# Front with x by halves, vectors copied between the last two roundings, and the retention's final state ahead of the first scores

**Profiler page.** How to read it: one execution, slowest core, us unless ns; L and a number is a source line. 1 busy time by engine, 2 the same in 40 slices (tenths; PEclk the granted TensorE clock), 3 DMA queues, 4 the chain that set the end, 5 groups by cost and what they waited for, 6 DMA issues and landing times.

```text
span 1122.8 us, 11729 instructions; the slowest of 8 cores (1114.6 to 1122.8 us)
## 1 busy us (share of the span) xinstructions
PE 1039.6 (93%) x4797; PEld 679.5 (61%) x4797; DVE 618.7 (55%) x649; ACT 447.3 (40%) x456; POOL 22.1 (2%) x36
## 2 busy tenths in 40 slices
PE   3889899999999999997999799989999999978995
PEld 2546457866667766686887347756655665545663
DVE  1332122332222522355443567389999999989986
ACT  2222112112222221237224531157776776646773
POOL 0000000000000000000000200000000000000000
PEclk9799899999999999998999865699999999989998
DMA  9989976367785278463223724589999999999970
GB/s 268 336 276 331 293 252 232 113 228 287 289 290 210 75 299 294 169 177 122 104 84 103 264 112 150 184 279 323 327 345 328 344 337 335 325 342 308 339 280 11
DMA packets 42088, 274.14 MB, mean 244 GB/s; under 512 B 6300, under 2 KB 7004, under 8 KB 10804
## 3 DMA queue, kind: packets, MB, share of 16 engines
q1 hardware_dynamic: 39796, 260.76, 68.1%
q0 software_dynamic: 2240, 12.63, 3.5%
HBM read 271.93 MB, written 1.44 MB: 243 GB/s over the span
## 4 chain that ended last, share of the span: by engine, by line
PE 77%; DVE 9%; DMA 5%; ACT 4%; issue 2%; SPq 1%; DVEq 0%; ACTq 0%
PE ps L792 63%; PE ps L816 6%; DMA ada_w<-w_ada 5%; DVE w_lo L1585 3%; ACT w_hi L1251 2%; PE ps L1080 1%; PE ps L1155 1%; PE ps L1104 1%; PE ps L1108 1%; PE ps L831 1%; DVE x L2000 1%; DVE stats L2001 1%; PE ps L1121 1%; PE ps L1036 1%; PE ps L1130 0%
## 5 line engine op out<-in xcount | busy, mean ns | idle before, releaser
L1585 DVE TENSOR_TENSOR w_lo<-raw,w_hi 128x2048 fp32r<-128x2048 f32 x162 | 370.3, 2291 | 264.3 <-ACT w_hi L1251 263.6
L1251 ACT ACTIVATE w_hi<-raw 128x2048 fp32r<-128x2048 f32 x166 | 317.4, 1913 | 303.0 <-PE ps L792 271.2
L792 PE MATMUL ps<-w_hi,h_hi 128*68 128x512 f32 (+1 forms) x416 | 164.9, 396 | 7.5 <-DVE w_lo L1585 6.6
L792 PE MATMUL ps<-w_hi,h_lo 128*68 128x512 f32 (+1 forms) x416 | 163.8, 394 | 0.0
L792 PE MATMUL ps<-w_lo,h_hi 128*68 128x512 f32 (+1 forms) x416 | 163.4, 393 | 0.0
L792 PE MATMUL ps<-h_hi,w_hi 128*128 128x512 f32 x376 | 156.3, 416 | 0.0
L792 PE MATMUL ps<-h_hi,w_lo 128*128 128x512 f32 x376 | 147.7, 393 | 0.0
L792 PE MATMUL ps<-h_lo,w_hi 128*128 128x512 f32 x376 | 147.6, 393 | 0.0
L792 PEld LDWEIGHTS ps<-h_hi,w_hi 128*128 128x128 f32 x376 | 71.3, 190 | 70.8 <-issue 58.1
L816 PE MATMUL ps<-ada_w,cond_act 128*32 128x512 f32 x576 | 82.4, 649 | 28.1 <-DMA ada_w<-w_ada 28.1
L792 PEld LDWEIGHTS ps<-w_hi,h_hi 128*68 128x68 f32 (+1 forms) x416 | 62.6, 151 | 38.8 <-DVE w_lo L1585 7.3
(11 more groups left out here) (303 smaller groups left out, 989.3 us busy)
## 6 DMA issues: line engine op xcount, KB each, us to landing
raw<-w_all SPq DMA_DIRECT2D x166, 1024.0 KB, 13.6
ada_w<-w_ada SPq DMA_DIRECT2D x72, 1024.0 KB, 9.2
x<-x_in SPq DMA_DIRECT2D x4, 512.0 KB, 10.6
ada_bias<-b_ada SPq DMA_DIRECT2D x8, 256.0 KB, 4.8
m_lng<-ln_g POOLq DMA_DIRECT2D x5, 272.0 KB, 6.5
m_lnb<-ln_b POOLq DMA_DIRECT2D x5, 272.0 KB, 10.3
m_gate<-mods POOLq DMA_DIRECT2D x5, 264.0 KB, 5.5
decay<-t_decay SPq DMA_DIRECT2D x1, 1088.0 KB, 8.8
```

The costliest lines, as they stand in the source:

```text
L792: mm = pe.matmul(into, l, r, start=first and step == 0, stop=final and step == 2)
L1251: act.activation(w_hi[cut][:, :], raw[slot][:, :], ACT.Identity).then_inc(ev("hi_done"), 1)
L1585: dve.tensor_tensor(w_lo[cut][:, :], raw[slot][:, :], w_hi[cut][:, :].bitcast(F32), ALU.subtract).then_inc(ev("lo_dve"), 1)
```

**Timings so far.**

- time, median of 3 runs (lowest to highest): 1122.94 us (1122.51 to 1123.31)
- the profiled execution's own time: 1125.21 us
- its span, slowest core (all cores): 1122.8 us (1114.6 to 1122.8)
- PE, DVE, ACT busy: 93%, 55%, 40%
- chain that ended last: PE 77%, DVE 9%, DMA 5%, ACT 4%
- `w_all` loads: 166 of 1024 KB, 13.6 us to landing
- `w_ada` loads: 72 of 1024 KB, 9.2 us to landing

**Reference program.**

```python
def _swiglu(h, w_in, w_out):
    a, b = jnp.split(h @ w_in, 2, axis=-1)
    return (jax.nn.silu(a) * b) @ w_out

for l in range(DEPTH):                       # DEPTH = 2, D_MODEL = 1024
    mods = (silu(c) @ w_ada[l] + b_ada[l]).reshape(B, 1, 9, D_MODEL)
    sh, sc, g = mods[:, :, 0], mods[:, :, 1], mods[:, :, 2]
    f = _swiglu(x * (1.0 + sc) + sh, w_ffn_in[l, 0], w_ffn_out[l, 0])
    x = _layernorm(ALPHA * x + 0.5 * g * f, ln_g[l, 0], ln_b[l, 0])
    ...                                      # mixer with mods 3..5, second FFN with mods 6..8

# the even mixer: forgetting attention heads beside retention heads
logf = log_sigmoid(fg + b_f)
of = _fox_prompt(qf, kf, vf, logf)           # and cached keys for the samples
S, orr = _ret_scan(qr, kr, vr, S0)           # S: the final state, an output
y = concat([of, silu(gr) * head_norm(orr)]) @ w_out
```

**Patch.**

- x is loaded in two halves of its columns: the left half ahead of `ada` items 1 to 3, the right half after the first weight chunk. The right half is transposed between the first products, which are now in a function of their own.
- In the first round 3 `ada` items fewer are multiplied (21 rather than 24), in the last round 3 more. A quad of 8 items may now lie across two rounds: its first part is copied to `ada_part`, and the fold adds both.
- SyncE refills a weight buffer of the first feed-forward one chunk later than before.
- ScalarE copies the turned norm vectors ahead of the last rounding of `gr`, not after its SiLU.
- The 16 products of the retention's final state move from after the eighth head to before the first head's scores.

```diff
-            for j in range(TT):
-                sp.dma_start(x[:, j, :], a["x_in"][j * 128:(j + 1) * 128, :]).then_inc(ev(f"x_in{j}"), 16)
+            load_x(0)
+            for i in range(1, 4):
+                ada_load()
             load_chunk()
-            for i in range(1, FIRST):
+            load_x(1)
+            for i in range(4, FIRST):
                 ada_load()
...
-        steps = {0: (4, 5, 6), 10: (0, 1, 2, 4)}.get(g, (0, 1, 2, 3, 4, 5, 6) if g < ROUNDS[0][1] else (0, 1, 2, 4, 5, 6))
-        for step in steps:
+        for step in {0: (4, 5, 6), 8: (0, 1, 2, 3, 4, 5, 6), 9: (0, 1, 2, 3, 4, 5, 6), 10: (0, 1, 2, 4, 5)}.get(g, (0, 1, 2, 4, 5, 6)):
...
-                while next_w[0] < FREE_FROM + 6 and (WIDE_FROM if next_w[0] == NEW_SLOT else before_in_slot(next_w[0])) <= c + 1:
+                ahead = 0 if c < WIDE_FROM - 1 else 1
+                while next_w[0] < FREE_FROM + 6 and (WIDE_FROM if next_w[0] == NEW_SLOT else before_in_slot(next_w[0])) <= c + ahead:
...
+                    if q == 0 and k < 2:
+                        pe.wait_ge(*((ev("x_right"), 2) if k else (ev("x_rest"), 16 * TT)))
+                        turn_x(2 * k, 1, 2)
+                        turn_x(2 * k + 1, 1, 0)
...
+                    if name == "gr" and q == 0:
+                        act.wait_ge(ev("vectors_turned"), 2)
+                        act.wait_ge(ev("qr_roped"), 1)
+                        act.activation(vectors[:, :], ps[:, 3, 0:256], ACT.Identity).then_inc(ev("vectors_made"), 1)
...
+            pe.wait_ge(ev("tail_made"), TT)
+            pe.wait_ge(ev("q_wide_made"), SLOTS)
+            for m in range(4):
+                for j in range(TT):
+                    mm = pe.matmul(ps[:, 1, m * 128:(m + 1) * 128], kr_tok[:, j, m * 128:(m + 1) * 128],
+                                   vr_tok[:, j, m * 128:(m + 1) * 128], start=j == 0, stop=j == TT - 1)
+            mm.then_inc(ev("ret_state_turned"), 1)
...
             fox_scores(0)
+            pe.wait_ge(ev("ret_state_made"), 2)
             fox_scores(1)
...
-            pe.wait_ge(ev("tail_made"), TT)
-            pe.wait_ge(ev("masked"), NH)
-            for m in range(4):
-                for j in range(TT):
-                    mm = pe.matmul(ps[:, 0, m * 128:(m + 1) * 128], kr_tok[:, j, m * 128:(m + 1) * 128],
-                                   vr_tok[:, j, m * 128:(m + 1) * 128], start=j == 0, stop=j == TT - 1)
-            mm.then_inc(ev("ret_state_turned"), 1)
```

More of the change, by code:

```diff
@@ L62 @@
 QUADS = ADA_ITEMS // KT
-CUT_ADA = ()
+STAGES = FIRST // 4
 RAW_RING = 4
@@ L165, in ada_used_after, with round_of, sums_plan, sums_after @@
 def ada_used_after(g, step):
[L167 to L174, removed]
+    return max([FIRST] + [i + 1 for (h, q, k), items in ADA_AFTER.items() for i in items if i >= FIRST and (h, 4 * q + k) <= (g, step)])
+def round_of(g):
+    return [r for r, (g0, g1) in enumerate(ROUNDS) if g0 <= g < g1][0]
+def sums_plan():
+    ends = {}
+    for (g, q, k), items in ADA_AFTER.items():
+        for i in items:
+            if i >= FIRST:
+                ends[(i // KT, round_of(g))] = (g, 4 * q + k, i)
+    return [(quad, r, g, step, i) for (quad, r), (g, step, i) in ends.items()]
+SUMS = sums_plan()
+ROUND_OF_ADA = {i: round_of(g) for (g, q, k), items in ADA_AFTER.items() for i in items}
+def sums_after(g, step):
+    return [n for n, (_, _, h, at, _) in enumerate(SUMS) if (h, at) == (g, step)]
+def closes(n):
+    return SUMS[n][4] % KT == KT - 1
+def parts_of(quad):
+    return [n for n, v in enumerate(SUMS) if v[0] == quad]
 def out_tiles(n):
@@ L216 @@
 NCONST = const_layout()
[L217 removed]
+NFIRST = CONST["fold"][1]
 def core_tables(core):
@@ L404, in build_step @@
         cond_act = put("cond_act", [128, KT, 32], R_HTS)
[L405 to L409, removed]
+        ada_sums, mod_rows, ada_bias, ada_part = (put(t, [128, 512], R_T + KB8 + u * 2048) for u, t in enumerate((
+            "ada_sums", "mod_rows", "ada_bias", "ada_part")))
         first_ada = [*ada_w, *(put(f"ada_w{3 + s}", [128, 4, 512], R_G + s * KB8) for s in range(4)), put("ada_w7", [128, 4, 512], R_GATE)]
@@ L659, in _ @@
                         for k in range(4):
-                            if fold_after(g, q, k) is not None:
-                                store_quad(fold_after(g, q, k))
+                            for n in sums_after(g, 4 * q + k - 1):
+                                if closes(n):
+                                    store_quad(SUMS[n][0])
                             for i in ADA_AFTER.get((g, q, k), ()):
@@ L803, in ada @@
                 into = ps[:, ada_bank(i), :]
[L804 to L812, removed]
-                else:
[L814 to L817, removed]
+                if i < FIRST:
+                    first, last = i % 4 == 0, i % 4 == 3
+                else:
+                    first, last = i % KT == 0 or ROUND_OF_ADA[i - 1] < ROUND_OF_ADA[i], i in [v[4] for v in SUMS]
+                    if first:
+                        pe.wait_ge(ev("sums_copied"), STAGES + parts_of(i // KT - 2)[-1] + 1 if i // KT > 2 else STAGES)
@@ L818, in ada, with first_turn @@
+                pe.wait_ge(*ada_landed(i))
+                for u in range(4):
+                    mm = pe.matmul(into[32 * u:32 * u + 32, :], cond_act[:, 2 * (i % 4) + u // 2 if i < FIRST else i % KT, :],
+                                   (first_ada[i] if i < FIRST else ada_w[i % ADA_RING])[:, u, :], start=first, stop=last)
                 mm.then_inc(ev("ada_used"), 1)
-            def first_turn(half):
-                pe.wait_ge(ev("sums_copied"), half + 1)
+            def first_turn(stage):
+                pe.wait_ge(ev("sums_copied"), stage + 1)
@@ L823, in first_turn @@
                 for t in range(4):
-                    mm = pe.matmul(ps[:, 3, 6 * (4 * half + t):6 * (4 * half + t) + 6], ada_sums[:, 128 * t:128 * t + 128], cst("sel_first"),
-                                   start=True, stop=True)
+                    at = 24 * stage + 6 * t
+                    mm = pe.matmul(ps[:, 3, at:at + 6], ada_sums[:, 128 * t:128 * t + 128], cst("sel_first"), start=True, stop=True)
                 mm.then_inc(ev("first_turned"), 1)
             def fold(quad):
-                pe.wait_ge(ev("sums_copied"), quad + 2)
@@ L831, in fold @@
-                pe.matmul(ps[:, fold_bank(quad), :], cst("fold"), ada_sums[:, :], start=True, stop=True).then_inc(ev("folded"), 1)
+                n = parts_of(quad)
+                pe.wait_ge(ev("sums_copied"), STAGES + n[-1] + 1)
+                mm = pe.matmul(ps[:, fold_bank(quad), :], cst("fold"), ada_sums[:, :], start=True, stop=len(n) == 1)
+                if len(n) > 1:
+                    mm = pe.matmul(ps[:, fold_bank(quad), :], cst("fold"), ada_part[:, :], start=False, stop=True)
@@ L833, in turn_tile, with turn_x @@
+                mm.then_inc(ev("folded"), 1)
+            def turn_x(j, half, bank):
+                for t in range(4):
+                    mm = pe.transpose(ps[:, bank, t * 128:(t + 1) * 128], x[:, j, (4 * half + t) * 128:(4 * half + t + 1) * 128], ident)
+                mm.then_inc(ev("turned"), 1)
             def turn_tile(n, j, bank):
                 for half in range(2):
-                    if n:
-                        pe.wait_ge(ev("normed"), j + 1)
+                    pe.wait_ge(ev("normed"), j + 1)
@@ L853, in _, with first_products @@
             first_turn(0)
+            def first_products(q):
+                c = AT["in", 0, 0, q]
+                pe.wait_ge(ev("hi_done"), c + 1)
+                w = lambda u, width: (w_hi[cut_set(c)][:, u:u + width], w_lo[cut_set(c)][:, u:u + width])
+                tiles = range(4 * q, 4 * q + 4)
+                for k, col in enumerate((0, 256, 128, 384)):
+                    into = ps[:, 4 + k, :]
+                    if k == 0:
+                        for t in tiles:
+                            pe.wait_ge(ev("h_hi"), t + 1)
+                            pe.matmul(into, w(t % 4 * 512, 128)[0], big_hi[0][:, t, :], start=t == 0, stop=False)
+                        pe.wait_ge(ev("lo_dve"), c + 1)
+                        for t in tiles:
+                            pe.matmul(into, w(t % 4 * 512, 128)[1], big_hi[0][:, t, :], start=False, stop=False)
+                        for t in tiles:
+                            pe.wait_ge(ev("h_lo"), t + 1)
+                            mm = pe.matmul(into, w(t % 4 * 512, 128)[0], big_lo[0][:, t, :], start=False, stop=t == KT - 1)
+                    else:
+                        for t in tiles:
+                            mm = parts(into, w(t % 4 * 512 + col, 128), (big_hi[0][:, t, :], big_lo[0][:, t, :]), t == 0, t == KT - 1)
+                            if (q, k, t) == (0, 3, 1):
+                                first_turn(1)
+                    if k == 3:
+                        mm.then_inc(ev("w_used"), 1)
+                    elif q == 1:
+                        mm.then_inc(ev("in_done"), 1)
```

(153 more changed lines are left out.)

118 lines of the change are left out of this document (31 added, 87 removed).

**Forecast.** TensorE was taken to bound the kernel almost everywhere (93% busy). Gains of 3 + 8 + 4 + 2.3 less 1.5 made about 16 us, giving 1107 us, range 1099 to 1116.

**Effect.** New time over old: 1.0118, so slower.

The changed kernel took 1136.44 us (median of 4, 1135.13 to 1185.24) beside 1122.72 us before (median of 4, 1121.89 to 1123.31): ratio 1.0118, 95% interval 1.0098 to 1.0138. It is slower by 1.2%. The comparison leaves out executions in which one die (cores 0 to 3, or 4 to 7) ends over 1% later than the other; since two pairs of cores on different dies can be held back at once, executions with held-back cores stay in it, and they are the subject here.

The account below looks back on a forecast made before the run.

Parts of the forecast that it names:

- the first sentence of the prediction: Whole kernel: TensorE 93% busy, so the change pays only where it idles or the mixer's three-engine chain is shortened.
- The way named to a slower time: First eight groups wait a few microseconds each for late weights, state products delay all heads by 5.9 us: near 1128 us.
- First products: Kernel start: products begin at 36.5 us; two megabytes fewer loaded ahead of them, about 6 us earlier.
- Their second half: Second half of the first products, from 55.3 us: weights still the twelfth megabyte, transposes in between; 3 us gained.
- Waits of the first round: Between 59 and 182 us TensorE waits 11.1 us for conditioning weights; 8 us of it won.
- What moving three conditioning items costs later: Items' own work only moves to the last round; two split quads add copies and folds, 1.5 us.
- Vectors copied earlier: TensorE idle from 624.9 to 629.2 us: forget gate's products follow at once, 4 us gained.
- Final state: Products moved ahead of first scores: slot products 4.8 us earlier, first mask some 2.5 us later, net 2.3 us gained.
- Sum at the entry of the row stages: All savings less the added copies and folds: about 16 us gained.

Follow-up runs that it names:

- its second run: The changed kernel run once more without an edit, beside the kernel before: 1136.96 us, ratio 1.0126.
- the front alone: The changed kernel with the vector copy and the final state's products put back as in the kernel before: 1151.17 us, ratio 1.0208.

**Why the prediction was wrong.**

The main cause of the slower time is TensorE's granted clock in the row stages (the four sub-layers that each core does on its own rows, from 732 us on). At least one pair of cores (0 and 1, 2 and 3, 4 and 5, or 6 and 7) is held back in each of the 12 executions of the changed kernel whose cores were listed; the traces show 0.81 there, between the levels of 0.5 (1.2 GHz) and 1.0 (2.4 GHz). In the profiled execution it cost cores 0 and 1 28 us (on core 0 the first row feed-forward took 112.3 us, and 101.2 on core 2, which kept its clock; the last 106.3 and 95.3), and cores 6 and 7, which went down once and not twice, 17 us. The Trainium skill, "TensorE: Matmul & The Clock Gate", Part 1, tells of a peak-current limiter at 13/16 of the clock, which takes a whole die once three of its cores run dense matmuls and holds it while the load lasts. The level agrees (0.81 here). The extent does not: in the profiled execution cores 2 and 3 kept 1.00 beside cores 0 and 1 of their die, and core 0 had its clock back at about 902 us in the midst of a dense feed-forward; here the measurement decides.

The change led to it by bringing the cores of a pair together. Before, each core waited a time of its own for the front's loads (6.7 to 11.1 us between 59 and 182 us), and the cores of the four pairs came out of the first round's inputs 0.6, 6.3, 4.2 and 4.3 us apart, and to the row stages 2.5 to 7.4 us apart. With these waits gone it was 0.2, 2.9, 1.6 and 0.6 us, and at the row stages 0.3, 7.0, 1.3 and 0.9. That the waits were what spread them is read from these two traces; the parts of the front were not run apart. That closeness is what costs the clock was tested. With about 10 us of useless products on the odd cores the changed kernel kept its clock in all 7 executions on a chip and took 1119.3 us, 0.9969 of before (0.9956 to 0.9982), and in 3 of 4 on another chip; on the first of the two, with the same products on whole pairs (cores 2, 3, 6 and 7) it lost it in 9 of 12; without them in 6 of 6. So it is not the front's load, which was the same and more, and it does not take three or four cores of a die together.

The step that failed is the first sentence of the prediction: TensorE bounds the kernel, so the change pays only where TensorE is idle or the mixer's chain is shortened. It took the long dense stages behind the change as fixed in length and carried every saving unchanged to the end. They depend on when the two cores of a pair reach them: core 0 entered 15.5 us earlier (732.0 us, not 747.5) and left 12.3 us later. The way named to a slower time (late refills, all heads delayed by 5.9 us) did not occur: on no core did TensorE wait for weights between 59 and 182 us (0.0 us), and the first mask came at 646.5 us, not at 658.7.

Point by point, by medians over the eight cores of the two profiled executions where nothing else is said:

- First products 6 us earlier: right, 5.9 us. Their second half 3 us earlier: too much, it gained 1.3 us on core 0 (55.9 to 54.6).
- Waits of the first round, 8 us won: under-sized. All 11.1 us went, and with three items moved out the round's input stage ends 13.4 us earlier.
- What moving three conditioning items costs later: 1.5 us for copies and folds was reckoned, and the items' own work as moved at no net cost; the lead shrank from 13.4 to 5.0 us by the end of the third round's inputs, 8.4 us. On core 0 the items are 3.2 us there (152 records of 20.2 us, not 128 of 17.0), the folds of the parts 1.0 us in each of two rounds, a third fold of a quad 1.1 us, and in the second round TensorE waits 1.9 us for VectorE's `weighted`, which it had not done before.
- Vectors copied earlier, 4 us: right, 4.2 us between the first projection and the forget gate, where the lead goes from 5.1 to 9.3 us. Another 2.5 us came before the cumulative sums, not foreseen: on core 0 the forget gate's products had run at a granted clock of 0.50 for 5.7 us behind the wait, and now run at 1.00.
- Final state, net 2.3 us: right in direction, under-sized. The first scores lost 3.9 us of the lead (2.5 reckoned), the slot products won 8.0 us (4.8 reckoned), net 4.1; 1.8 us of it went back behind the slot products. The time from which the 4.8 us were counted, 715.9 us, was 715.7 by its row (715.20 and 0.47).
- Sum at the entry of the row stages: 14.4 us earlier, 16 forecast. That the two are near is luck in part: the front gave 5.0 us, not the 9.5 reckoned (3 + 8 - 1.5), and the mixer 9.4 us, not 6.3 (4 + 2.3). Cores that kept their clock ended at 1101.9 to 1109.1 us; 1107 us was forecast for the slowest.

**What to carry to other kernels.**

Look at each core's span and granted clock before reading the slowest core's page: here the work up to the row stages became 14.4 us shorter and the time got worse, and the list of cores shows where. A saving ahead of a dense stage can change when the cores reach it relative to one another (0.3 us apart and not 2.5 for cores 0 and 1); if a pair then shows 0.81, stagger the cores of the pair and compare, since 10 us of delay on every other core cost less here than the 28 us of lower clock. A stall that differs from core to core can be worth more than its own length: 14.4 us were won here and 28 lost.

**What the runs showed of the hardware.**

- A third clock level, 0.81, shared by the two cores of a pair (0 and 1, 2 and 3, 4 and 5, 6 and 7), and not always by their die: in the profiled execution after, 0 and 1 and 6 and 7 had it, 2 to 5 did not. In 11 executions, none of them traced, both pairs of a die were lowered.
- It went with the pair's cores arriving together: 36 of 48 pairs that ended within 1 us, 8 of 150 that ended over 4 us apart.
- On core 0 it set in at 741 us, just behind the entry of a row feed-forward, where TensorE had come back to 1.00 from 0.5 at 736 us; on 12 of the 14 cores that went down ahead of the last feed-forward it was so, about 5 us behind that return. With the front alone cores 4 and 5 went down at 729 us, in the mixer's last products.
- On all 14 (in the traces of the changed kernel, its second run, the one with cores 2, 3, 6 and 7 delayed, and the front alone) this first stretch at 0.81 lasted 161 to 163 us, and ended in the midst of dense products. A second stretch, in the last feed-forward, lasted until its products ended (on core 0 from 1024.5 to 1121.5 us).
- Between 120 and 440 us, where TensorE of all eight cores was busy almost without a gap (317.5 us or more of 320) at 0.99 to 1.00, it was not seen. VectorE was busy 17.5 of 60 us there on core 0 (120 to 180 us), and 95 of 115 us in the row stage; whether that matters is not shown, as core 2 kept its clock there with 105.6.
